# A decoder layer's retention branch: the query decay moves into per-tile rotary tables, the norm's epsilon becomes a bias

### What is the reference?

```python
rq = rotary(rq.reshape(B, T, RET_HEADS, RET_DK), pos)
rk = rotary(rk.reshape(B, T, RET_HEADS, RET_DK), pos) * (RET_DK ** -0.5)
...
        diff = b[:, :, :, None, 0] - b[:, :, None, :, 0]      # b: running sum of log gamma_h
        decay = jnp.exp(jnp.where(causal, diff, -jnp.inf))
        A = jnp.einsum('bhtd,bhsd->bhts', qb, kb) * decay
        o = jnp.einsum('bhts,bhsv->bhtv', A, vb) + jnp.einsum('bhtd,bhdv->bhtv', qb * jnp.exp(b), S)
...
def head_rmsnorm(o, w):
    return o * lax.rsqrt(jnp.mean(o * o, axis=-1, keepdims=True) + NORM_EPS) * w.astype(jnp.float32)
```

### What was edited?

The queries are multiplied by gamma^(t+1) after all: per tile, GpSimd multiplies the tile's cosine and sine table by the four heads' powers (`qtab`, two times four heads times 64 columns in f32), and DVE's two query products read this table in place of `cs`. The epsilon is then the same for all rows, and goes into the Ln on ScalarE as a bias; both epsilon products and their constant go. The table of powers (`gtab`) is loaded earlier in the queue.

```diff
-            load_consts(((gtab, gtab_d),), d_gt)          # after load_x_mixer(2)
+            load_consts(((gtab, gtab_d),), d_gt)          # after load_cs(0)
...
+            def decayed_cs(i):
+                if i == 0:
+                    g.wait_ge(d_gt, 16)
+                g.wait_ge(d_cs[i // 2 % 2], 16 * (i // 4 + 1))
+                if i >= 1:
+                    g.wait_ge(v_rotq, i)
+                tab = cs[i // 2 % 2][:, :, i % 2, :].unsqueeze(2).broadcast_to([128, 2, 4, 64])
+                pw = gtab[:, 0 if i < 16 else 1, 2, :].unsqueeze(1).unsqueeze(3).broadcast_to([128, 2, 4, 64])
+                g.tensor_tensor(out=qtab, in0=tab, in1=pw, op=ALU.mult).then_inc(g_qtab, 1)
...
+            decayed_cs(0)
             rotated_q(0)
+            decayed_cs(1)
             rotated_q(1)
             rotated_k(0)
             rotated_k(1)
-            g.wait_ge(d_gt, 16)
+            decayed_cs(2)
...
                 normed_hg(j)
+                if s + 1 < NT:
+                    decayed_cs(s + 1)
                 stage(2 * j)
...
             def sums_ret(j):
-                pe.matmul(ps[T1], lhsT=ones, rhs=sqr, start=True, stop=False)
-                pe.matmul(ps[T1], lhsT=ones[0:2, :], rhs=epsr[0:2, 0 if j < 16 else 1, :],
-                          start=False, stop=True).then_inc(p_ssr, 1)
+                pe.matmul(ps[T1], lhsT=ones, rhs=sqr, start=True, stop=True).then_inc(p_ssr, 1)
...
             def sample_sums(s):
-                mm = pe.matmul(ps[7][:, 0:256], lhsT=ones, rhs=sq, start=True, stop=s >= 2)
-                if s < 2:
-                    mm = pe.matmul(ps[7][:, 0:256], lhsT=ones[0:2, :], rhs=epsr[0:2, 1, 256 * s:256 * s + 256], start=False, stop=True)
-                mm.then_inc(p_sss, 1)
+                pe.matmul(ps[7][:, 0:256], lhsT=ones, rhs=sq, start=True, stop=True).then_inc(p_sss, 1)
...
             def rotary(i, cb):        # DVE
+                if cb == 0:
+                    v.wait_ge(g_qtab, i + 1)
+                    pv = ps[bank].rearrange("p (h two d) -> p h two d", h=4, two=2)
+                    for k in range(2):
+                        op = v.tensor_tensor(out=rt[k].rearrange("p (h two) d -> p h two d", two=2), in0=pv,
+                                             in1=qtab[:, k].unsqueeze(2).broadcast_to([128, 4, 2, 64]), op=ALU.mult)
+                    op.then_inc(v_rotq, 1)
+                    return
...
             def rstd_ret(j):
-                a.activation(out=rsr, in_=ps[T1 if j < 16 else 7], func=AF.Ln, scale=1.0 / 128).then_inc(a_lr, 1)
+                a.activation(out=rsr, in_=ps[T1 if j < 16 else 7], func=AF.Ln, scale=1.0 / 128, bias=epst[:, 0:1]).then_inc(a_lr, 1)
...
             def rstd_sample(s):
-                if s < 2:
-                    a.activation(out=rsr[:, 0:256], in_=ps[7][:, 0:256], func=AF.Ln, scale=1.0 / 128.0).then_inc(a_ls, 1)
-                else:
-                    a.activation(out=rsr[:, 0:256], in_=ps[7][:, 0:256], func=AF.Ln, scale=1.0 / 128.0, bias=epst).then_inc(a_ls, 1)
+                a.activation(out=rsr[:, 0:256], in_=ps[7][:, 0:256], func=AF.Ln, scale=1.0 / 128.0, bias=epst).then_inc(a_ls, 1)
```

More of the change, by code:

```diff
@@ L94, in build_nc @@
     nwT_d = din("nwT", [128, 2])
-    epsr_d = din("epsr", [2, 2, 512], BF16)
     lbl_d = din("lbl", [128, 2, 4])
@@ L98, in build_nc @@
     cs_d = din("cs", [9, 128, 2, 2, 64])
-    gtab_d = din("gtab", [128, 2, 2, 4])
+    gtab_d = din("gtab", [128, 2, 3, 4])
     masks_d = din("masks", [128, 4, 128], BF16)
@@ L119, in build_nc @@
         ident = A("ident", [128], BF16)
-        gtab = A("gtab", [2, 2, 4], F32)
+        gtab = A("gtab", [2, 3, 4], F32)
         masks = A("masks", [4, 128], BF16)
         nwT = A("nwT", [2], F32)
-        epsr = A("epsr", [2, 512], BF16)
+        qtab = A("qtab", [2, 4, 64], F32)
         ones = A("ones", [128], BF16)
@@ L267, in build_nc @@
         d_gt = sem("d_gt")
+        g_qtab = sem("g_qtab")
         a_ss1 = sem("a_ss1")
@@ L372, in build_nc @@
         v_y = sem("v_y")
-        NCST = 4
+        NCST = 3
         FREE = {5: a_tanh, 4: a_silq, 3: a_gate, 7: a_gateh, 0: v_rotq, 1: v_rotk, 2: v_vp, 6: a_vph}
@@ L461, in _ @@
             load_x_mixer(4)
-            load_consts(((nwT, nwT_d), (masks, masks_d), (epsr[0:2], epsr_d), (rowm, rowm_d)), d_cst)
+            load_consts(((nwT, nwT_d), (masks, masks_d), (rowm, rowm_d)), d_cst)
             load_cs(1)
@@ L1239, in rotary @@
                 v.tensor_tensor(out=rt[r0 + 1], in0=pv, in1=bc_mid(tab[:, 1, i % 2, :], 8),
-                                op=ALU.mult).then_inc(v_rotq if cb == 0 else v_rotk, 1)
+                                op=ALU.mult).then_inc(v_rotk, 1)
             def decay(i):
@@ L1858, in _consts @@
     lg = np.log(gam)
-    gtab = np.zeros((128, 2, 2, 4), dtype=f32)
-    epsr = np.zeros((2, 2, 512), dtype=ml_dtypes.bfloat16)
+    gtab = np.zeros((128, 2, 3, 4), dtype=f32)
     p = np.arange(128)
@@ L1863, in _consts @@
         gtab[:, kind, 0, :] = np.exp(-(j[:, None] + 1) * lg[None, :]) * SCALE
-        e = (128 * EPS * np.exp(-2 * (j[None, :] + 1) * lg[:, None])).reshape(512)
-        epsr[0, kind] = e.astype(ml_dtypes.bfloat16)
-        epsr[1, kind] = (e - epsr[0, kind].astype(np.float64)).astype(ml_dtypes.bfloat16)
+        gtab[:, kind, 2, :] = np.exp((j[:, None] + 1) * lg[None, :])
     gtab[:, 0, 1, :] = np.exp(128 * lg)[None, :]
@@ L1885, in _consts @@
         "gtab": gtab,
-        "epsr": epsr,
         "masks": masks.astype(bf),
```

### What did one profiled run look like?

How to read it: one execution, slowest core, us unless ns; L and a number is a source line. 1 busy time by engine, 2 the same in 40 slices (tenths; PEclk the granted TensorE clock), 3 DMA queues, 4 the chain that set the end, 5 groups by cost and what they waited for, 6 DMA issues and landing times.

```text
span 922.3 us, 18074 instructions; the slowest of 8 cores (919.2 to 922.3 us)
## 1 busy us (share of the span) xinstructions
PE 868.4 (94%) x5907; PEld 521.0 (56%) x5986; DVE 427.7 (46%) x641; ACT 444.3 (48%) x818; POOL 294.9 (32%) x310
## 2 busy tenths in 40 slices
PE   2669999999999999899999999999999999999997
PEld 2336676667666674664456545654465445644763
DVE  3654776766667657421145122442266215721512
ACT  4656877878778755531236222641254125411421
POOL 1201655556545544331015300530045103610220
PEclk9879999999999999999999999999999999999999
DMA  8990699999996019666656985699559965894794
GB/s 250 333 308 24 67 144 120 134 138 118 143 125 107 2 36 317 207 227 226 244 185 220 323 279 183 217 298 306 184 159 320 297 230 183 258 312 153 240 305 147
DMA packets 36989, 186.04 MB, mean 202 GB/s; under 512 B 4514, under 2 KB 6818, under 8 KB 22436
## 3 DMA queue, kind: packets, MB, share of 16 engines
q1 hardware_dynamic: 32020, 166.01, 55.4%
q0 software_dynamic: 4880, 18.88, 17.6%
HBM read 185.92 MB, written 36.70 MB: 241 GB/s over the span
## 4 chain that ended last, share of the span: by engine, by line
PE 86%; DMA 6%; ACT 3%; issue 2%; DVE 2%; SPq 0%; POOL 0%; DVEq 0%; ACTq 0%; POOLq 0%
PE ps L1039 25%; PE ps L1087 22%; PE ps L740 11%; PE ps L750 10%; PE ps L935 5%; DMA wf<-w_in 4%; PE ps L1061 2%; DMA xt<-x 2%; PE ps L1006 1%; PE ps L826 1%; PE ps L746 1%; PE ps L954 1%; ACT win L1536 1%; PE ps L910 1%; PE ps L761 1%
## 5 line engine op out<-in xcount | busy, mean ns | idle before, releaser
L1039 PE MATMUL ps<-h2T,wring 128*128 128x384 bf16 (+1 forms) x1488 | 233.7, 317 | 0.8
L1087 PE MATMUL ps<-wring,aT 128*128 128x512 bf16 x935 | 210.4, 379 | 1.3
L711 POOL TENSOR_TENSOR aT<-rl 128x384 bf16<-128x384 f32 (+1 forms) x96 | 82.0, 854 | 364.6 <-ACT rl L1772 364.1
L1039 PEld LDWEIGHTS ps<-h2T,wring 128*128 128x128 bf16 x1488 | 144.2, 98 | 81.5
L1772 ACT ACTIVATE rl<-ps 128x384 f32<-128x384 f32 (+1 forms) x192 | 89.5, 472 | 143.3 <-PE ps L1039 138.5
L1087 PEld LDWEIGHTS ps<-wring,aT 128*128 128x128 bf16 x960 | 93.4, 98 | 110.4
L750 PE MATMUL ps<-win,ogT 128*128 128x512 bf16 x525 | 129.5, 393 | 16.6 <-ACT win L1536 11.4
L740 PE MATMUL ps<-ogT,win 128*128 128x256 bf16 x1024 | 124.6, 277 | 6.9 <-ACT win L1536 2.9
L1405 DVE TENSOR_TENSOR aT<-rl 128x384 bf16<-128x384 f32 (+1 forms) x96 | 62.0, 649 | 110.9 <-ACT rl L1772 110.8
L740 PEld LDWEIGHTS ps<-ogT,win 128*128 128x128 bf16 x1024 | 98.9, 99 | 25.1 <-issue 11.0
L750 PEld LDWEIGHTS ps<-win,ogT 128*128 128x128 bf16 x544 | 51.4, 100 | 72.6 <-issue 21.1
(11 more groups left out here) (173 smaller groups left out, 1138.9 us busy)
## 6 DMA issues: line engine op xcount, KB each, us to landing
wring<-wu_s SPq DMA_DIRECT2D x48, 1024.0 KB, 5.9
wring<-wd_s SPq DMA_DIRECT2D x48, 1024.0 KB, 10.4
wf<-w_in SPq DMA_DIRECT2D x16, 1024.0 KB, 12.1
xt<-x SPq DMA_DIRECT2D x17, 512.0 KB, 19.6
Xb<-x SPq DMA_DIRECT2D x17, 512.0 KB, 11.0
wu_s<-w_up POOLq DMA_DIRECT2D x8, 1024.0 KB, 24.2
wd_s<-w_down POOLq DMA_DIRECT2D x8, 1024.0 KB, 47.5
y<-Xb SPq DMA_DIRECT2D x16, 512.0 KB, 10.8
```

Source lines behind the costliest of these rows:

```text
L711: g.tensor_tensor(out=aT[:, f, 0:n], in0=rl[m % 4][:, 0:n], in1=rl[m % 4][:, 0:n], op=ALU.mult).then_inc(g_aT, 1)
L1039: mm = pe.matmul(ps[bank][:, 0:n], lhsT=wup[w % NR][:, kc, (f % 4) * 128:(f % 4 + 1) * 128], rhs=h2T[:, kc, 0:n], start=kc == 0, stop=kc == 7)
L1087: mm = pe.matmul(ps[2 * l + half], lhsT=aT[:, 4 * q + f, l * 128:(l + 1) * 128], rhs=wdn[w % NR][:, f, half * 512:(half + 1) * 512], start ...
```

### How long did it take before?

| | |
|---|---|
| median of 3 runs | 924.92 us (924.81 to 925.11) |
| profiled execution, slowest core, its span | 922.3 us (cores 919.2 to 922.3) |
| busy: TensorE, its weight load | 868.4 us (94%), 521.0 us |
| busy: DVE, ACT, POOL | 427.7, 444.3, 294.9 us |
| chain that ended last | PE 86%, DMA 6%, ACT 3%, issue 2%, DVE 2% |

### What was expected?

The prediction took TensorE to set the mixer's pace: 924.9 - 6.4 (epsilon products) - 0.4 (MLP) + 0.5 (later start), about 918.6 us. It forecast 918.9 us, as some gain may turn into waits, range 917.0 to 922.0.

### What happened to the run time?

The edit hardly moved the run time (-0.29%).

The changed kernel took 922.68 us (median of 11 runs) against 925.11 us for the kernel before (11 runs in the same sessions): ratio 0.9971, 95% interval 0.9962 to 0.9980. It is faster, by 0.3%, less than half of the forecast. The profiled execution has a span of 919.6 us on its slowest core (917.0 to 919.6 over the cores).

A forecast was written before the change was run, and what follows sets the result against it.

The forecast's parts named there:

- the price of one product: Mixer, between the sum of squares and the next full product: without the two-row epsilon product, 0.40 us less a tile, 6.4 us in sixteen.
- What leaves TensorE should leave the end time: Mixer, where TensorE was said to set the pace: time removed from it shortens the kernel, 6.4 us in sixteen tiles.
- gain that turns into waits for ScalarE or VectorE: Mixer: some of the gain may become waits for ACT or DVE, so 918.9 us was forecast against a sum of about 918.6.
- TensorE's busy share of 97%: Mixer, 190 to 230 us: TensorE is busy 38.88 of 40 us and so sets the pace.
- a quarter or more: Mixer, 190 to 230 us: DVE, ACT and POOL each have a quarter or more of the time free.
- The tables are free: Seventeen added 128x512 products on POOL, each like one of 1.04 us, fit its idle time; nothing moves onto the path.
- The strongest way to the other side: Mixer: tables delay state decay and rotated queries by 1.04 us; seventeen TensorE waits of about 0.6 us give 928 us; slower 0.05.
- The 0.5 us put down for a later start: Kernel start: the table must wait for one small transfer more, worth perhaps 0.5 us.
- A half-width product: MLP: two half-width epsilon products removed, perhaps 0.2 us each, 0.4 us in the sum.

### Why was the prediction wrong in its size?

**The direction and the price of one product were right.** The forecast was 918.9 us, from 0.40 us for each of sixteen two-row epsilon products; measured were 922.68 us. Between the products on either side there were 0.62 us with the epsilon and 0.21 us without it, and a step of the mixer in which TensorE sets the pace fell from 18.74 to 18.32 us, by 0.42 (a step runs from the first transpose of its queries to that of the next).

**The step that failed: "What leaves TensorE should leave the end time", taken sixteen times.** Only the seven odd steps (3 to 15) became shorter; the eight even steps kept their time (18.82 us before and after; 20.51 in step 2; 18.94 and 18.93 in step 16), and so did the stretch after the loop with the last tile's product (15.89 and 15.97 us). So 7 x 0.42 = 2.9 us was won in place of 6.4; for gain that turns into waits for ScalarE or VectorE the forecast had allowed 0.3 us, and it was 3.5. This is the main cause: in half of the steps TensorE was already waiting for ScalarE and VectorE behind the place of the epsilon product, and the time taken from it only lengthened the first of these waits. The HGRN2 sum of squares waits for ScalarE's Ln, the next step's first projection for a bank that VectorE's rotary products of the keys free, and the retention scores for VectorE's copy of the transposed queries and keys. Counted from the start of an even step, these three products begin at 14.85, 17.08 and 21.69 us in the kernel before and at 14.94, 17.08 and 21.68 us in the changed one. The waits can be seen in the kernel before, in an even step that begins at 189.02 us (Ln and sum, first projection, copy, scores):

```profile
203.13 0.59 ACT L1607 ACTIVATE rsr<-ps 128x512 f32<-128x512 f32 x1
...
203.83 0.10 PEld L851 LDWEIGHTS ps<-sqh,ones 128*128 128x128 bf16 x1 [0.54 <-issue]
...
206.07 1.66 PEld L740 LDWEIGHTS ps<-ogT,win 128*128 128x128 bf16 x16 [0.60 <-issue]
...
209.77 0.68 DVE L1176 COPY qkT<-ps 128x1024 bf16<-128x1024 bf16 x1
...
210.67 0.24 PEld L787 LDWEIGHTS ps<-qkT 128*128 128x128 bf16 x4 [0.30 <-issue]
```

The step from which the prediction read its price (rows at 215 to 221 us) is an odd one. TensorE's busy share of 97% in a stretch of 40 us was a mean over two kinds of steps. Of ScalarE's time 22% was free there, not a quarter or more, and the third of DVE's time that is free said nothing about the 11.8 us of an even step in which DVE is nearly never free. DVE's timeline of such a step in the changed kernel, which begins at 186.94 us:

```profile
196.59 0.75 DVE L1228 SCALAR_TENSOR_TENSOR t1r<-ps,nwT,gateP 128x512 f32<-128x512 f32 x1 [1.20 <-ACT sqr L1613]
197.61 1.22 DVE L1277 TENSOR_TENSOR_SCAN B<-scanm,B 128x512 f32<-128x512 f32 x1 [0.27 <-ACT B L1588]
198.75 1.26 DVE L1250 TENSOR_TENSOR rt<-ps,qtab 128x512 f32<-128x512 f32 x2
200.85 0.69 DVE L1286 SCALAR_TENSOR_TENSOR ktP<-B,B 128x512 bf16<-128x512 f32 x1 [0.83 <-ACT B L1600]
201.46 1.22 DVE L1291 SCALAR_TENSOR_TENSOR qtP<-B,B 128x512 bf16<-128x512 f32 x1
...
203.79 1.21 DVE L1277 TENSOR_TENSOR_SCAN B<-scanm,B 128x512 f32<-128x512 f32 x1
...
206.76 1.01 DVE L1170 TENSOR_SCALAR hbf<-xt,ss 128x1024 bf16<-128x1024 f32 x1
207.69 0.68 DVE L1186 COPY qkT<-ps 128x1024 bf16<-128x1024 bf16 x1
...
208.62 0.38 PE L802 MATMUL ps<-qkT 128*128 128x128 bf16 x4 [0.17 <-issue]
```

DVE enters this stretch with work released before the place of the epsilon product (its gate at 196.59, against 198.30 for the sum), idles only 0.27 and 0.83 us for ScalarE, and ends with the copy (L1186) that the next retention scores (L802) read. The copy ends 21.4 us after the step's start, with the epsilon product and without it.

The runs show that no single wait holds the pair of steps, and that the waits behind Ln lead to this queue. With the epsilon products alone taken out of the kernel before (920.93 us), even steps kept 18.83 us as well. In the changed kernel, freed of the wait for Ln (921.42 us), of the wait for the bank behind DVE's rotary products (920.59 us), or of both (920.08 us), two steps took 37.25, 37.14 and 37.25 us, as against 37.14 without these edits: each time TensorE met DVE a little later (0.11 us of the 37.25 come from one wait more before the scores). With DVE's order changed so that the copy came 0.67 us later, two steps took 0.66 us more; with the copy moved one operation forward, 0.93 us earlier, they took 0.32 us less, all that the wait before the scores had held.

Two things stay open. The 0.32 us are not the 0.42 us of the epsilon product come back. In step 14 no normalisation of x stands ahead of the copy in either kernel: it ends at 20.50 us and the scores don't wait for it, and yet they come at 21.36 us before and after, and the step keeps its 18.82 us. There the waits for Ln and for the banks suffice. No run took all of the waits away, and none tried the earlier copy on the kernel before. And the queue may not be DVE's alone. With the rotary products of the keys moved forward, DVE's 0.83 us of idle time were gone, but its scan (L1277) took 2.28 us for 1.21 beside a product of GpSimd's that ScalarE's Exp releases 15.66 us after the step's start in both kernels, and the copy ended at the same 21.43 us. How much of that time is set by GpSimd and ScalarE is not shown, since no run moved GpSimd's work.

**The tables are free, as forecast.** The epsilon products taken out of the kernel before, with no table added, gave a ratio of 0.9967 to it, and the whole change 0.9971, with intervals of 0.0012 (about 1 us) and less to either side; odd and even steps took the same in both to 0.01 us. POOL's wait for the rotated queries stayed at 49 us. The strongest way to the other side, 928 us through tables that delay the state decay, did not come about. The 0.5 us put down for a later start can't be told from the spread of the cores, whose first step begins between 71.6 and 74.6 us before and between 72.1 and 74.4 us after.

**A loss that was not in the sum: x tiles that come late.** What the steps took beyond their undisturbed time was 0.67 us a core before and 1.57 us after (one profiled execution of each), 0.9 us of the gain, while ScalarE's idle time for them went from 4.6 to 6.8 us on the profiled core. The DMA share is 1.00 while POOL stages the MLP's weights, and a load of x takes about 22 us in both kernels; that shorter steps ask for it sooner than it comes is the likely reason, not a tested one. With two steps at 37.80 us the loss was 0.39 us, with 36.82 us it was 3.02; but with 37.91 us it was about 1.3, most of it on three cores.

**The MLP gave a little more than forecast**: from its first product to the end 548.59 us before and 547.94 us after, 0.65 us (medians of the cores). A half-width product took 0.30 us, 0.41 us between its neighbours with it and 0.11 us without, where the prediction had put down 0.2. Together: 2.9 + 0.65 - 0.9 - 0.1 (after the loop) = 2.55 us, against 2.4 us measured (925.11 to 922.68). The interval of the measured ratio is 0.8 us to either side, so that the sum agrees this well is in part luck.

### What carries over to other kernels?

Before counting a saving once for every repetition, look at each kind of repetition by itself and follow the engine from the place of the saving to its next wait: here idle times of 0.54 us before a sum and of 0.30 us before the scores, in every second step of the kernel before, said that ScalarE and DVE were the later ones there. When a freed wait moves to the next instruction and the period stays, stop freeing waits and look for the queue that they all lead to. A step that gets shorter also shortens the time that its loads have.

### What did the runs show of the hardware?

- A product of two rows costs more than its columns suggest: a product of the same 512 columns and 128 rows takes about 0.22 us of the stream, the two-row product 0.41 us, with the weight load idle for 0.42 us before it and 0.23 us after. With 256 columns the two-row product took 0.30 us where the full one takes 0.11. So about 0.19 us of either is not columns. The Trainium skill, TensorEngine Tiling (Array Packing), Key Properties, says that changing the tiling mode drains the engine; the idle time on both sides agrees with a drain, but no run here shows that a change of mode is its reason.
- DVE operations that read two SBUF tiles were longer beside work of POOL's: the query factor 0.68 us in one run and 1.76 us in another, the scan 1.21 us and 2.29 us. In the run with two rotary products moved ahead, the 0.83 us of idle time was filled, and the longer factor and scan gave it back, so that the copy ended at the same 21.43 us. The row of the scan with both the other bank and the rotary products moved ahead, and POOL's beside it:

```profile
203.29 1.34 POOL L652 TENSOR_TENSOR ogT<-t1r,rsr 128x512 bf16<-128x512 f32 x1 [0.95 <-ACT rsr L1629]
203.42 2.29 DVE L1278 TENSOR_TENSOR_SCAN B<-scanm,B 128x512 f32<-128x512 f32 x1
204.58 1.66 POOL L613 TENSOR_TENSOR ktm<-rt,rt 128x256 bf16<-128x256 f32 x1
```

  The Trainium skill, SBUF — State Buffer, SBUF: two separate sides, says that a DVE operation with two SBUF inputs and a GpSimd operation that reads SBUF exclude each other on a shared pair of ports; the trace agrees: the scan took 2.29 us where POOL's product (L652) had started before it, and 1.21 us in the changed kernel, where the scan started first and POOL's next product (L613) took 1.45 us.
- The Ln with a bias took 0.68 us where the one without took 0.59 us (128x512 f32 from PSUM).
